# Splitting the K and V page fetches of a decoder step between SP's queue and the Activation queue

## The chip, the core and the metric

The kernel runs on one core of a Trainium2 chip. Its engines are TensorE (PE in the rows; PEld is its weight load), VectorE (DVE), ScalarE (ACT), GpSimd (POOL) and SyncE (SP). Each has an instruction stream of its own; they meet through semaphores. Transfers between the chip's memory and the core are issued by SP, ScalarE or GpSimd and carried by the core's 16 DMA engines. The metric is device time in microseconds (us) of one execution of the whole kernel.

## The reference

One inference step of a decoder layer for 256 prompt tokens and 8 sample tokens, all in 32-bit floats:

```python
q_sb, k_sb, v_sb, q_mem, p_rw, g_sb, g_mem, g_rw = _split(x @ w_in, IN_SPLITS)
o_sb  = sb_mix(q_sb, k_sb, v_sb, sb_bias)          # stick-breaking attention, 8 heads of 64
o_mem = _mem_attend(q_mem, mem_k, mem_v)           # cross-attention, 4 heads of 128, 256 memory tokens
o_rw, shift, wkv = _rwkv7(p_rw, shift0, wkv0, ...) # RWKV-7, 8 heads of 64
merged = sigmoid(g_sb)*(o_sb @ w_sb_o) + sigmoid(g_mem)*(o_mem @ w_mem_o) + sigmoid(g_rw)*(o_rw @ w_rw_o)
h = LN(alpha*x + merged @ w_out);  y = LN(alpha*h + MoE(h))   # top 4 of 32 experts
```

A sample token attends to 2048 past positions. Its keys and values lie in a pool of 160 pages of 128 positions (512 features, 256 KB a page), and a page table says which 16 pages belong to each of the 8 samples. So 128 K pages and 128 V pages are fetched, each from an address that is only known when the table has been read.

## The kernel before, in words

The instruction streams are written out by hand, one function per engine, with explicit semaphore waits; the order in each function is the order on that engine.

**The ring of slabs.** Everything that the work before the experts reads from memory in bulk passes through `ring`, four slots of 16 KB per partition (2 MB each). `phase1_stream` (lines 57 to 68) gives the order: a slab of the input projection (`win`, 512 columns), then two K slabs, then the next `win`, and so on to `win` 7; the two halves of the memory projection (`mkv`) with K 14 and K 15 between; sixteen V slabs, with two gate slabs among the last ones; then the memory caches, the output projections, more gates. A K or V slab holds eight pages, half a sample. Slab n goes to slot n mod 4. `last_reader` (lines 384 to 403) names the event that frees a slot: for a `win` slab the last product of its four feature tiles, for a K slab VectorE's reduction (`k_used`), for two V slabs the value product of their sample (`pv`).

**SP** (lines 440 to 519) walks the stream: it waits for the last reader of the slab four places earlier and issues the load. `win`, `gate` and `mkv` slabs are one DMA of 2 MB. For a K or V slab SP issues eight DMAs (lines 472 to 476), and before each it reads the page number from the table in SBUF into a register (`value_load`, line 474). A slab's consumer waits in `arrived` (lines 371 to 378) until the slot's semaphore `page{s}_landed` has counted all eight.

**TensorE** transposes the tokens, then takes the `win` slabs in order: chunk c is four feature tiles `p` of 8 matmuls each (lines 724 to 753). Before chunk 2 it transposes the memory tokens (`memT`), the parameters and the shift state (lines 725 to 739), and before each chunk from the first on it broadcasts a sample's query (`qb`, line 742) for VectorE. PSUM has eight banks; `psum_plan` fixes which result uses which, and TensorE waits until the last result in a bank has been copied out. Then come the memory projection (`mk`, `mv`), transposes for the outputs, and the sums of the stick-breaking weights.

**VectorE** multiplies each K slab by the broadcast query (line 1567) and reduces it to logits (line 1573): two passes over the slab.

**ScalarE** (lines 1311 to 1546) copies results out of PSUM with `move`: half of the token transposes, all of `memT` and the feature tiles `p` (lines 1321 to 1329), then `mk`, `mv`, the transposed outputs. After that it computes exponentials and logarithms: for the samples (lines 1346 to 1351), for four pairs of heads of the prompt (lines 1353 to 1362, loop variable g4), and the softmax of four memory heads (lines 1373 to 1383, loop variable h). An exponential after a logarithm needs another function table, loaded by an instruction of its own just before it. In each g4 step TensorE also multiplies one sample's V slabs (`sample_values`, lines 831 to 845), and again in each h step, where pieces of the gate and output products (`branches`) fill the gaps.

**The experts** run last: sixteen pairs, each with twelve 2 MB weight loads that SP issues as a ring of six buffers comes free (lines 491 to 513).

Of the kernel before, what the change touches and what calls it, by code (L numbers as in the profile page):

```python
# [23 lines left out]
KT = D // P  # L24
# [6 lines left out]
N_PAGES = 160  # L31
# [10 lines left out]
RING = 4  # L42
# [189 lines left out]
def build(nc, A, O):  # L232
# [6 lines left out]
    with ctx:  # L239
# [131 lines left out]
        def arrived(eng, name):  # L371
            s = slot_of[name][0]
            if name in page_count:
                eng.wait_ge(sem(f"page{s}_landed"), page_count[name])
            elif name in mem_count:
                eng.wait_ge(sem(f"mem{s}_landed"), mem_count[name])
            else:
                eng.wait_ge(landed[s], landed_count[name])
# [28 lines left out]
        for s in range(RING):  # L407
            np_so_far = nm_so_far = 0
            for name in stream:
                if slot_of[name][0] == s and name[0] in ("K", "V"):  # L410
                    np_so_far += 16 * 8
                    page_count[name] = np_so_far
                if slot_of[name][0] == s and name[0] in ("mK", "mV"):
                    nm_so_far += 16 * 4
                    mem_count[name] = nm_so_far
# [17 lines left out]
        def freed_by(name):  # L433
            return free[G.where[name][0]]

        col = lambda i: pcol[:, i:i + 1]
        block = ctx.enter_context(nc.Block())

# [2 lines left out]
        def _(sp):  # L441
# [1 line left out]
            sp.dma_start(pages[:], A["page_table"].rearrange("b n -> (b n)").unsqueeze(0)).then_inc(sem("pages_in"), 16)  # L443
            win = A["w_in"][0].rearrange("(k p) n -> p k n", p=P)
            mkv = A["w_mem_kv"][0].rearrange("(k p) n -> p k n", p=P)
            kc = A["cache_sb_k"][0].rearrange("g p h d -> g p (h d)")
            vc = A["cache_sb_v"][0].rearrange("g p h d -> g p (h d)")
            mkc = A["cache_mem_k"][0].rearrange("b (m p) h d -> p b m (h d)", p=P)
            mvc = A["cache_mem_v"][0].rearrange("b (m p) h d -> p b m (h d)", p=P)
            wo = [A[n][0].rearrange("(k p) n -> p k n", p=P) for n in ("w_sb_o", "w_mem_o", "w_rw_o")]  # L450
# [2 lines left out]
            for n, name in enumerate(stream):  # L453
# [9 lines left out]
                elif name[0] == "gate":  # L463
                    c0 = GATE0 + 1024 * name[1] + 512 * name[2]
                    sp.dma_start(d8, win[:, :, c0:c0 + 512]).then_inc(landed[s], 16)
                elif name[0] == "mkv":
                    c0 = 512 * name[1]
                    sp.dma_start(d8, mkv[:, :, c0:c0 + 512]).then_inc(landed[s], 16)
                elif name[0] in ("K", "V"):

                    src = kc if name[0] == "K" else vc
                    for j in range(8):
                        at = 8 * name[1] + j
                        page = sp.value_load(pages[0:1, at:at + 1], min_val=0, max_val=N_PAGES - 1)  # L474
                        sp.dma_start(d8[:, j, :], src[bass.ds(page, 1), :, :].rearrange("g p n -> p (g n)")).then_inc(  # L475
                            sem(f"page{s}_landed"), 16)
                elif name[0] in ("mK", "mV"):
                    src = mkc if name[0] == "mK" else mvc
                    for b in range(4):
                        sp.dma_start(dst.rearrange("p (b m n) -> p b m n", b=4, m=2)[:, b], src[:, 4 * name[1] + b]).then_inc(  # L480
                            sem(f"mem{s}_landed"), 16)
                elif name[0] == "wo":
                    sp.dma_start(dst.rearrange("p (k n) -> p k n", k=4), wo[name[1]]).then_inc(landed[s], 16)
                else:
                    sp.dma_start(dst.rearrange("p (k n) -> p k n", k=4),
                                 wout[:, 4 * name[1]:4 * name[1] + 4, :]).then_inc(landed[s], 16)
# [825 lines left out]
        def _(act):  # L1312
# [5 lines left out]
                act.activation(dst, src_of(b), func, **k).then_inc(freed_by(name), 1)  # L1318


            for k in range(0, KT, 2):
                move(("xT", k), xT[:, k, :], lambda b: b[:, 0:T])
            for ft in range(FT):
                if ft == 8:
                    for k in range(KT):
                        move(("memT", k), memT[:, k, 0:NP_TOK], lambda b: b[:, 0:NP_TOK])
# [2 lines left out]
                move(("p", ft), pT[:, ft, :], lambda b: b[:, 0:T])  # L1329

            gone(act, "params")
            for h in range(MH):
                move(("mk", h), mkT[:, h, :], lambda b: b[:, 0:NP_TOK])
            for tt in range(2):
                move(("mv", tt), mvtok[:, tt, :], lambda b: b[:, :])
            for tt, (t0, rows) in enumerate(TOK):
# [6 lines left out]
                move(("shift_out", j), shout[0:9, 512 * j:512 * j + w], lambda b: b[0:9, 0:w])  # L1343


            act.wait_ge(sem("negabs_s"), 1)
            link(act.activation(sa_, sa_, ACT.Exp))
            act.activation(sa_, sa_, ACT.Ln, bias=1.0).then_inc(sem("ln_s"), 1)
            act.wait_ge(sem("arg_s"), 2)
            zsf = zs[:].rearrange("p b n h -> p (b n h)")  # L1350
            act.activation(zsf, sa_, ACT.Exp).then_inc(sem("w_s"), 1)

            for g4 in range(4):
# [3 lines left out]
                act.wait_ge(sem("negabs_p"), g4 + 1)  # L1357
                link(act.activation(np_, np_, ACT.Exp))
                act.activation(np_, np_, ACT.Ln, bias=1.0).then_inc(sem("ln_p"), 1)  # L1359
                act.wait_ge(sem("arg_p"), g4 + 1)  # L1360
                act.activation(wp_, zp, ACT.Exp).then_inc(sem("exp_p"), 1)
                move(("so", g4), pT[:, Q0 + g4, 0:256], lambda b: b[:, 0:256])
# [10 lines left out]
            for h in range(MH):  # L1373
# [4 lines left out]
                                         bias=mst[:, 2 + qt:3 + qt], accum_out=mst[:, 4 + qt:5 + qt])  # L1378
                ins.then_inc(freed_by(("mz", h)), 1)
                gate_sums(0, (2 * h,))  # L1380
                move(("mpT", h), mpT.rearrange("p a b -> p (a b)"), lambda b: b[:, :])
                gate_sums(0, (2 * h + 1,))
                move(("mo", h), pT[:, MQ0 + h, 0:256], lambda b: b[:, 0:256])

            move("so_s", orow[0:NB, :], lambda b: b[0:NB, :])
# [646 lines left out]
```

## Time and profile before

| | us |
|---|---|
| three runs | 1788.75, 1793.08, 1792.41 |
| median of the runs | 1792.41 |
| profiled execution, its own time | 1782.31 |
| its span, first to last instruction | 1780.6 |
| busy TensorE / VectorE / ScalarE in the span | 1555.6 / 600.4 / 279.8 |
| mean granted clock of TensorE, as a share of the full one | 0.945 |

Times in the rows count from the start of the span. A row names the engine, the line of the kernel, the operation and the tile written and read (`ring<-in_cache_sb_k`: from the K pool into the ring). SPq and ACTq are the instruction queues of SP and ScalarE, whose register and DMA instructions are not counted as busy. A releaser in brackets is what ended the idle time before an instruction. The DMA share is the mean busy share of the 16 DMA engines.

### The profile page before, as it was taken

To read this page: it belongs to the slowest core of one execution; us is meant where nothing else is said; L and a number is where in the kernel's file an instruction comes from. 1 tells how busy PE (TensorE), PEld (TensorE's weight loads), DVE (VectorE), ACT (ScalarE), POOL (GpSimd) and SP (SyncE) were. 2 spreads that over 40 slices of the span, in tenths; PEclk is the share of its full clock that TensorE was granted. 3 is DMA by queue.
4 is the path that set the end of the run, shared out by engine and by line. 5 is a ranking of instruction groups with operands and counts; after the bars stand their busy time and mean duration, and the time that the engine had idled before them with its cause. 6 is when DMAs were issued, how large, how long until landed. Compare 5 with 4: busy or idle time off the path is not lost.

```text
span 1780.6 us, 20951 instructions
## 1 busy us (share of the span) xinstructions
PE 1555.6 (87%) x7762; PEld 816.1 (46%) x7762; DVE 600.4 (34%) x888; ACT 279.8 (16%) x538; POOL 111.4 (6%) x157
## 2 busy tenths in 40 slices
PE   7877857778898897889999999999999999999993
PEld 5766523455687775444333433333333333333331
DVE  2778633146634445431122112212121221112124
ACT  1100143113311111211011101110111111011102
POOL 7000000002033112000000000000000000000000
PEclk9889878888989998889999999999999999999997
DMA  8788788776311014539999999999999999999991
GB/s 298 233 289 266 271 263 270 251 263 189 119 24 48 4 45 166 204 138 410 410 410 409 410 410 410 409 409 410 410 410 409 410 410 410 409 409 410 410 410 50
DMA packets 165690, 533.84 MB, mean 300 GB/s; under 512 B 8592, under 2 KB 9675, under 8 KB 165603
## 3 DMA queue, kind: packets, MB, share of 16 engines
q1 hardware_dynamic: 161874, 521.17, 76.7%
q0 software_dynamic: 3760, 11.96, 2.5%
q8 instruction: 31, 0.51, 0.1%
q14 instruction: 25, 0.20, 0.0%
HBM read 528.65 MB, written 4.46 MB: 299 GB/s over the span
## 4 chain that ended last, share of the span: by engine, by line
PE 64%; DMA 19%; DVE 6%; issue 4%; SPq 4%; ACT 2%; DVEq 0%; ACTq 0%; POOL 0%
PE bank L705 62%; DMA projT<-in_w_gate_up 16%; DMA ring<-in_w_in 2%; PE bank L706 2%; SPq L474 2%; SPq L475 2%; DMA ring<-in_w_mem_kv 1%; DVE ring L1656 1%; DVE arena L1658 0%; ACT memT L1513 0%; DVE arena L1773 0%; DVE arena L1775 0%; DVE arena L1774 0%; ACT arena L1318 0%; ACT L1359 0%
## 5 line engine op out<-in xcount | busy, mean ns | idle before, releaser
L705 PE MATMUL bank<-arena 128*128 128x128 f32 (+9 forms) x2172 | 364.0, 355 | 55.3 <-DMA projT<-in_w_gate_up 17.1
L705 PEld LDWEIGHTS bank<-arena 128*128 128x128 f32 (+3 forms) x2172 | 241.1, 183 | 184.9 <-issue 105.5
L705 PE MATMUL bank<-projT,ring 128*128 128x264 f32 x1056 | 266.5, 409 | 42.4 <-DMA ring<-in_w_in 33.5
L705 PE MATMUL bank<-ring,memT 128*64 128x512 f32 (+2 forms) x1152 | 278.5, 596 | 16.3 <-ACT memT L1513 15.1
L705 PEld LDWEIGHTS bank<-projT,ring 128*128 128x128 f32 x1056 | 207.9, 202 | 90.4 <-DMA ring<-in_w_in 30.6
L705 PE MATMUL bank<-projT 128*64 128x512 f32 (+1 forms) x1056 | 238.2, 591 | 2.9 <-DMA projT<-in_w_gate_up 2.9
L705 PE MATMUL bank<-ring,projT 128*64 128x512 f32 x1024 | 232.2, 595 | 1.4
L1952 DVE TENSOR_SCALAR arena<-bank 128x256 f32<-128x256 f32 x64 | 27.2, 425 | 504.5 <-PE bank L705 504.5
L705 PEld LDWEIGHTS bank<-ring,memT 128*64 128x64 f32 (+2 forms) x1152 | 88.2, 140 | 169.3 <-issue 143.0
L705 PEld LDWEIGHTS bank<-projT 128*64 128x64 f32 (+1 forms) x1056 | 75.2, 140 | 139.1 <-issue 132.8
L705 PEld LDWEIGHTS bank<-ring,projT 128*64 128x64 f32 x1024 | 70.7, 137 | 146.5 <-issue 142.5
L1942 DVE TENSOR_TENSOR arena<-arena,bank 128x512 f32<-128x512 f32 x64 | 44.0, 688 | 204.4 <-PE bank L705 204.4
L1567 DVE TENSOR_TENSOR ring<-ring,bank 128x4096 f32<-128x4096 f32 x16 | 70.7, 4418 | 54.5 <-DMA ring<-in_cache_sb_k 33.6
L706 PE MATMUL bank<-ident,arena 128*128 128x128 f32 (+4 forms) x386 | 68.9, 296 | 22.3 <-DMA arena<-in_x_sample 8.0
L706 PEld LDWEIGHTS bank<-ident,arena 128*128 128x128 f32 (+4 forms) x386 | 42.0, 147 | 97.5 <-issue 85.2
L1318 ACT ACTIVATE arena<-bank 128x512 f32<-128x512 f32 (+7 forms) x98 | 47.6, 513 | 215.5 <-PE bank L705 171.3
L1509 ACT ACTIVATE arena<-arena 128x256 f32<-128x256 f32 x64 | 26.6, 416 | 341.3 <-DVE arena L1952 341.3
L1573 DVE TENSOR_REDUCE sample_logits<-ring 128x64 f32<-128x4096 f32 x16 | 70.7, 4420 | 0.6
L1318 ACT ACTIVATE projT<-bank 128x264 f32<-128x264 f32 (+2 forms) x68 | 26.0, 384 | 257.1 <-PE bank L705 245.6
L684 POOL DMA_DIRECT2D out_y_sample<-arena x1 | 0.5, 507 | 1010.7 <-DVE arena L1853 1010.7
L1513 ACT ACTIVATE memT<-bank 128x256 f32<-128x256 f32 x64 | 24.6, 384 | 233.1 <-PE bank L706 233.1
L705 PE MATMUL bank<-ring,sample_logits 128*32 128x512 f32 x256 | 31.7, 636 | 8.1 <-DMA ring<-in_cache_sb_v 7.9
(269 smaller groups left out, 911.8 us busy)
## 6 DMA issues: line engine op xcount, KB each, us to landing
ring<-in_w_gate_up SPq DMA_DIRECT2D x64, 2048.0 KB, 23.3
projT<-in_w_gate_up SPq DMA_DIRECT2D x64, 2048.0 KB, 23.2
ring<-in_w_down SPq DMA_DIRECT2D x64, 2048.0 KB, 23.4
ring<-in_cache_sb_k SPq DMA_DIRECT2D x128, 256.0 KB, 3.3
ring<-in_cache_sb_v SPq DMA_DIRECT2D x128, 256.0 KB, 3.0
ring<-in_w_in SPq DMA_DIRECT2D x13, 2048.0 KB, 9.4
ring<-in_w_mem_kv SPq DMA_DIRECT2D x2, 2048.0 KB, 11.4
ring<-in_cache_mem_k SPq DMA_DIRECT2D x8, 512.0 KB, 6.1
```

Of the source, the lines that this page charges most:

```text
L474: page = sp.value_load(pages[0:1, at:at + 1], min_val=0, max_val=N_PAGES - 1)
L475: sp.dma_start(d8[:, j, :], src[bass.ds(page, 1), :, :].rearrange("g p n -> p (g n)")).then_inc(sem(f"page{s}_landed"), 16)
L705: mm = lambda out, l, r, first, last, **k: pe.matmul(out, l, r, start=first, stop=last, **k)
L706: tr = lambda out, src, rows=P: pe.transpose(out, src, ident[0:rows, 0:rows])
L1318: act.activation(dst, src_of(b), func, **k).then_inc(freed_by(name), 1)
L1509: act.activation(sg[u % 2], gb[u % 2], ACT.Sigmoid, scale=SWA).then_inc(sem("sg_ready"), 1)
L1513: act.activation(hT[u // 2][u % 2], bank[6][:, 0:256], ACT.Copy).then_inc(sem("hT_ready"), 1)
L1567: prod_ = tt_(k, k, q[:, :].unsqueeze(1).to_broadcast([P, 8, W5]), ALU.mult)
L1573: v.tensor_reduce(zs[:, b_, 8 * half:8 * half + 8, :], slot(name).rearrange("p (n h d) -> p n h d", n=8, h=SBH), AX.X, ALU.add).then_inc(s ...
L1656: tt_(k, k, q[:, :].unsqueeze(1).to_broadcast([P, 2, W5]), ALU.mult).then_inc(freed_by(("mqb", b_)), 1)
L1942: tt_(yacc[:, tt, c], yacc[:, tt, c], bank[b][:, :], ALU.add).then_inc(sem("scatter_added"), 1)
L1952: ts(g_, chunk[:, 0:512:2], LIMIT, None, ALU.min).then_inc(sem("g_ready"), 1)
```

## The change

The eight fetches of a K or V slab are split: SP issues pages 0 to 3 and counts them on `page{s}_landed`, ScalarE issues pages 4 to 7 and counts them on `act_page{s}_landed`. A consumer waits for both counts. ScalarE waits for the slot's last reader itself. Its fetches stand at written-out places in its stream: K 0 and 1 at the very start, K 2i and 2i+1 before it copies the tiles of chunk i+1 (K 2 and 3 thus before the copies of `memT`), K 14 and 15 around the copies of `mk`, V 0 to 3 around the sample's exponential and logarithm, two V slabs in each g4 step (one in the last) between logarithm and exponential, and V 11 to 15 between the copies of the memory heads.

```diff
@@ arrived
             if name in page_count:
                 eng.wait_ge(sem(f"page{s}_landed"), page_count[name])
+                eng.wait_ge(sem(f"act_page{s}_landed"), page_count[name])
...
-                    np_so_far += 16 * 8
+                    np_so_far += 16 * 4
...
+        def fetch_pages(eng, name, first, landed_sem):
+
+            src = kc if name[0] == "K" else vc
+            dst = slot(name).rearrange("p (k n) -> p k n", k=KT)
+            for j in range(first, first + 4):
+                at = 8 * name[1] + j
+                page = eng.value_load(pages[0:1, at:at + 1], min_val=0, max_val=N_PAGES - 1)
+                eng.dma_start(dst[:, j, :], src[bass.ds(page, 1), :, :].rearrange("g p n -> p (g n)")).then_inc(
+                    sem(landed_sem), 16)
...
@@ SP
-                    src = kc if name[0] == "K" else vc
-                    for j in range(8):
-                        at = 8 * name[1] + j
-                        page = sp.value_load(pages[0:1, at:at + 1], min_val=0, max_val=N_PAGES - 1)
-                        sp.dma_start(d8[:, j, :], src[bass.ds(page, 1), :, :].rearrange("g p n -> p (g n)")).then_inc(
-                            sem(f"page{s}_landed"), 16)
+                    fetch_pages(sp, name, 0, f"page{s}_landed")
...
@@ ScalarE
+            def second_half(name):
+
+                n = stream.index(name)
+                if n >= RING:
+                    act.wait_ge(*last_reader(stream[n - RING]))
+                fetch_pages(act, name, 4, f"act_page{slot_of[name][0]}_landed")
+
+            act.wait_ge(sem("pages_in"), 16)
+            second_half(("K", 0))
+            second_half(("K", 1))
             for k in range(0, KT, 2):
                 move(("xT", k), xT[:, k, :], lambda b: b[:, 0:T])
             for ft in range(FT):
+                if ft % 4 == 0 and ft >= 8:
+                    second_half(("K", ft // 2 - 2))
+                    second_half(("K", ft // 2 - 1))
                 if ft == 8:
                     for k in range(KT):
                         move(("memT", k), memT[:, k, 0:NP_TOK], lambda b: b[:, 0:NP_TOK])
...
             gone(act, "params")
+            second_half(("K", 14))
             for h in range(MH):
                 move(("mk", h), mkT[:, h, :], lambda b: b[:, 0:NP_TOK])
+            second_half(("K", 15))
...
+            second_half(("V", 0))
+            second_half(("V", 1))
             act.wait_ge(sem("negabs_s"), 1)
             link(act.activation(sa_, sa_, ACT.Exp))
             act.activation(sa_, sa_, ACT.Ln, bias=1.0).then_inc(sem("ln_s"), 1)
+            second_half(("V", 2))
+            second_half(("V", 3))
             act.wait_ge(sem("arg_s"), 2)
...
                 act.activation(np_, np_, ACT.Ln, bias=1.0).then_inc(sem("ln_p"), 1)
+                second_half(("V", 2 * g4 + 4))
+                if g4 < 3:
+                    second_half(("V", 2 * g4 + 5))
                 act.wait_ge(sem("arg_p"), g4 + 1)
...
                 gate_sums(0, (2 * h,))
+                for i in ((11, 12), (14,), (15,), ())[h]:
+                    second_half(("V", i))
                 move(("mpT", h), mpT.rearrange("p a b -> p (a b)"), lambda b: b[:, :])
                 gate_sums(0, (2 * h + 1,))
+                if h == 1:
+                    second_half(("V", 13))
```

## Rows read from the trace of the kernel before

**Rows 1.** The page, the chain that ended last, shares of the span by line
```profile
PE bank L705 62%; DMA projT<-in_w_gate_up 16%; DMA ring<-in_w_in 2%; PE bank L706 2%; SPq L474 2%; SPq L475 2%; DMA ring<-in_w_mem_kv 1%; DVE ring L1656 1%; DVE arena L1658 0%; ACT memT L1513 0%; DVE arena L1773 0%; DVE arena L1775 0%; DVE arena L1774 0%; ACT arena L1318 0%; ACT L1359 0%
```
**Rows 2.** Windows of the expert loop: length, busy time per engine, PEclk, DMA share, GB/s
```profile
1000.00:1700.00 700.00, 668.07 (x3193) 255.25 (x3193) 137.78 (x299) 89.88 (x173) 0.00 (x0) 1.00 1.03 410
```
**Rows 3.** The chain in order of time: start us, us, what
```profile
2.08 15.85 DMA ring<-in_w_in
...
67.93 9.06 DMA ring<-in_w_in
77.03 17.52 PE bank L705 x64
95.27 0.34 SPq L475
96.37 0.34 SPq L475
...
112.57 9.40 DMA ring<-in_w_in
...
175.36 11.02 DMA ring<-in_w_mem_kv
```
**Rows 4.** Windows of a full queue and of a stretch of page issues
```profile
20.00:34.00 14.00, 14.00 (x61) 11.72 (x59) 0.00 (x0) 1.17 (x3) 11.70 (x31) 1.00 1.05 386
...
98.00:112.00 14.00, 14.00 (x67) 12.02 (x66) 7.49 (x3) 1.49 (x4) 0.00 (x0) 1.00 0.74 234
```
**Rows 5.** Timeline of TensorE: start us, us, engine, line, operation, count, idle before
```profile
55.19 14.41 PE L705 MATMUL bank<-projT,ring 128*128 128x264 f32 x64
...
239.95 3.64 PE L705 MATMUL bank<-ring,sample_logits 128*32 128x512 f32 x32 [0.21 <-ACT sample_logits L1351]
...
316.63 1.03 PE L705 MATMUL bank<-arena 128*128 128x256 f32 x4
...
342.46 3.64 PE L705 MATMUL bank<-ring,sample_logits 128*32 128x512 f32 x16 [7.88 <-DMA ring<-in_cache_sb_v]
350.08 6.82 PE L705 MATMUL bank<-projT,ring 128*128 128x264 f32 x16 [3.98 <-DMA ring<-in_w_in]
```
**Rows 6.** The page's groups, VectorE on K slabs: busy and mean ns, idle before
```profile
L1567 DVE TENSOR_TENSOR ring<-ring,bank 128x4096 f32<-128x4096 f32 x16 | 70.7, 4418 | 54.5 <-DMA ring<-in_cache_sb_k 33.6
...
L1573 DVE TENSOR_REDUCE sample_logits<-ring 128x64 f32<-128x4096 f32 x16 | 70.7, 4420 | 0.6
```
**Rows 7.** Instructions of a line: SP, ScalarE, VectorE load one flag; ns, starts
```profile
L515 SPq TENSOR_LOAD <-overflow x1: 278/278/278, 1722.5 to 1722.5; - x1
...
L1538 ACTq TENSOR_LOAD <-overflow x1: 485/485/485, 1748.5 to 1748.5; - x1
...
L1972 DVEq TENSOR_LOAD <-overflow x1: 549/549/549, 1736.2 to 1736.2; - x1
```
**Rows 8.** Instructions of line 1528, ScalarE's last copy before that load
```profile
L1528 ACT ACTIVATE arena<-bank x16: 589/589/589, 836.7 to 1749.5; 64x512 f32<-64x512 f32 x16
```
**Rows 9.** Line 475, SP's page fetches, from issue to landing
```profile
DMA to landing us min/median/max: 2.4/3.1/20.8
```
**Rows 10.** Line 465, SP's gate slabs, from issue to landing
```profile
DMA to landing us min/median/max: 7.7/8.1/10.4
```
**Rows 11.** Timeline of ScalarE: start us, us, engine, line, operation, count, idle before
```profile
223.20 1.04 ACT L1347 ACTIVATE arena<-arena 128x1024 f32<-128x1024 f32 x1
...
238.84 1.06 ACT L1351 ACTIVATE sample_logits<-arena 128x1024 f32<-128x1024 f32 x1 [10.94 <-DVEq L1601]
...
244.98 1.28 ACT L1361 ACT_TABLE_LOAD   x1
251.76 0.84 ACT L1361 ACTIVATE arena<-arena 128x768 f32<-128x768 f32 x1 [5.49 <-DVE arena L1635]
...
311.68 0.39 ACT L1318 ACTIVATE projT<-bank 128x264 f32<-128x264 f32 x1 [5.38 <-PE bank L705]
312.12 0.60 ACT L1318 ACTIVATE arena<-bank 128x512 f32<-128x512 f32 x1
```

More of the change, by code:

```diff
@@ L434, in freed_by @@
             return free[G.where[name][0]]
+        kc = A["cache_sb_k"][0].rearrange("g p h d -> g p (h d)")
+        vc = A["cache_sb_v"][0].rearrange("g p h d -> g p (h d)")
+        def fetch_pages(eng, name, first, landed_sem):
[6 more added lines that the diff above has]
+                    sem(landed_sem), 16)
         col = lambda i: pcol[:, i:i + 1]
@@ L445, in _ @@
             mkv = A["w_mem_kv"][0].rearrange("(k p) n -> p k n", p=P)
-            kc = A["cache_sb_k"][0].rearrange("g p h d -> g p (h d)")
-            vc = A["cache_sb_v"][0].rearrange("g p h d -> g p (h d)")
             mkc = A["cache_mem_k"][0].rearrange("b (m p) h d -> p b m (h d)", p=P)
```

## Prediction

> **What bounds the kernel now.** I read the page's chain of waits first. The largest single line is the matrix product; behind it stand the expert weights and, at 2% each, SP's lines 474 and 475, the register load and the issue of a K or V page [rows 1]. Then the windows: from 1000 to 1700 us the DMA engines move 410 GB/s at a full share [rows 2]. The expert loop lives on weights; its loads go out as TensorE uses chunks up, so it starts when the work before it ends and takes the same time afterwards. What the first 400 us win or lose reaches the end whole.
>
> In those 400 us the chain of waits shows SP issuing page after page, at 95.27, 96.37 and so on, 1.10 us apart, sixteen of them before the next weight slab at 112.57 [rows 3]. The window of that stretch shows 234 GB/s at a DMA share of 0.74, which is 262 KB in 1.12 us; with a full queue, from 20 to 34 us, the same engines move 386 [rows 4]. So the page stretches are limited by SP's issue, not by transfer. What waits for it is the weight slab behind the pages: issued at 67.93, it lands 9.06 us later, and TensorE, which has idled meanwhile, starts on it at 77.03 and takes 17.52 us [rows 3] for what took 14.41 at 55.19 [rows 5]. VectorE needs 4.42 + 4.42 us per K slab [rows 6]; 8.84 is what eight issues take. Two slabs, 17.7 us, are the floor per weight chunk; two chunks take 44.6 us now (67.93 to 112.57), 22.3 each [rows 3].
>
> **What the change does, part by part.** 128 of the 256 fetches leave SP for ScalarE's queue; none is added. They are in order there, so each counts where a copy or an exponential stands behind it.
>
> The price of one on ScalarE is in no row. A fetch loads the page number into a register, works out the address and issues; on SP 1.10 us. The nearest row is the register load that the engines do of one flag: 278 ns on SP, 485 on ScalarE, 549 on VectorE [rows 7]. ScalarE's is 0.21 longer, so I take 1.31 us: 5.2 for four, 10.5 for eight. The ends are SP's 1.10 and, with VectorE's load, 1.38. The Trainium skill (DMA: Bandwidth & Descriptors, section Latency and other measured facts) gives about 600 ns for such a load, which no run here shows; by that, 1.43 and some 6 us more in the sum.
>
> Does ScalarE's work cover them? In the last pass the flag's load starts at 1748.5, one copy before the copy that starts at 1749.5 [rows 7, 8]: fetches may overtake work that is already released, but they wait behind any that is not, and everything later waits behind them.
>
> *Start.* ScalarE's eight fetches go out from 2.1 us, beside the first weight slab (2.1 MB) and GpSimd's loads. The slab lands after 15.85 us, at 17.9 [rows 3], while two queues share the engines. With three, SP's third of 386 GB/s [rows 4] is 129, 16.3 us for 2.1 MB; with about 3 us for issue and completion (a lone page takes 2.4 in all, [rows 9]) the slab lands near 21.4: +3.5. Bounds: 0, if SP's queue keeps its share, and 5.4, if ScalarE's 2.1 MB come first.
>
> *Fetches before the memory copies.* Slabs K 2 and 3 are fetched when tile 7 is done, in front of the eight copies of the memory tokens. TensorE needs those, then parameters and a query broadcast, before its chunk at 55.19 [rows 5]. It waits 10.2 us longer (10.5 less the overlap with the copy before). Its chunk, 14.4 us long, then ends at 55.19 + 3.5 + 10.2 + 14.4 + 1.2 = 84.5, the 1.2 an estimate for a chunk after idling, less than the 3.1 us that the chunk at 77.03 lost so. Before, the end was 69.6, but a wait for weights followed until 77.0 and now does not.
>
> *Chunk loop.* K 4 is issued then; its second half is out after 5.2 us and landed 2.4 later (the shortest landing, [rows 9]): 92.1. From here loads take 6.3 MB / 386 GB/s = 16.3 us per chunk, VectorE 17.7, so VectorE sets the pace: K 4 to 11 are 8 x 8.84 = 70.7 us, to 162.8. K 11 frees the slot of the memory projection's weights; a slab lands at best in 7.7 us [rows 10]: 170.5, against 186.4, where the wait that began at 175.36 ends [rows 3]. SP's sixteen issues become eight, 9 us, and cost nothing as VectorE covers them. Without that cover (340 GB/s with both queues mixed: 18.5 us a chunk) four chunks lose 3 us.
>
> *Before the sample's exponential.* From 186.4 to the exponential at 223.20 are 36.8 us of products, transposes and copies [rows 3, 11]. V 0 and 1 now stand before it: eight fetches, 10.5, of which 0.9 run while the last copies do. 170.5 + 36.8 + 9.6 = 216.9: **-6.3 us**. V 2 and 3 stand behind the logarithm, where ScalarE waits for VectorE's running sums until 238.84 [rows 11]: 10.5 and a table load from about 226 end before it and cost nothing.
>
> *Four head pairs.* In each, ScalarE loads a table behind the logarithm, at 244.98, and waits until the exponential at 251.76 [rows 11]. The fetches wait for the value product, done at 239.95 + 3.64 = 243.6 [rows 5], take 10.5, and the 1.28 us table load, hidden now, comes behind them: 255.4, +3.6. Three pairs have eight: **+11**. The fourth has four, 5.2 + 1.28, and fits.
>
> *Four memory heads.* Head 0 fetches V 11 and 12 between the copy at 311.68 and that at 312.12 [rows 11]; TensorE needs the latter at 316.63 [rows 5]. 311.5 + 10.5 + 0.6 = 322.6, +6.0; head 1 with four adds 0.9. Against this, TensorE waits 7.88 us for V 13 and 3.98 for the gate slab behind it [rows 5]. SP issues V 13 in 4.5 us less, so the gate slab leaves 4.5 earlier and lands in the median 8.1 instead of some 10.1 [rows 10]: 6.9 - 4.5 - 2.0 = **+0.4** (up to +2.5 if it still takes 10).
>
> **Sum:** -6.3 + 11 + 0.4 = +5.1 us. The profiled execution took 1782.3, of which 1780.6 is the span, so 1787.4; the median of the runs is 1792.4, 0.6% higher, and the forecast on that footing is **1797.5 us**. Of the fetches on ScalarE some 48 lie on the path (8 before the copies, 4 for K 4, 8 before the exponential, 24 in the pairs, 4 late), so 0.1 us in the price of one is 4.8 us in the end.
>
> **Rivals.** *ScalarE fetches at SP's pace.* At 1.10 us the same places cost 48 x 0.21 = 10.1 less, and the 1.2 after idling shrinks as TensorE idles less: -5.0 to -6.2, **1787 us**, faster; without the start's delay 1783. The sum turns at 1.20 us; from 1.10 down the gain can be measured. For it: one load of one flag is a thin sample, and the rest of a fetch is the same work on either sequencer. Against: the flag's load, the only one ScalarE does, was long on both computing engines shown and short on SP. Chance 0.36.
>
> *The DMA engines are the bound.* If a page costs them its 1.1 us whoever issues it, the chunk loop stays at 22.3 us, and only delays remain: 3.5 + 10.2 less the 6.5 us wait of TensorE that absorbs part, 9.6, 11 and 0.4: about +28, **1820 us**. Against it are 386 GB/s with pages in the queue and the share of 0.74 in page stretches [rows 4]; for it only that 0.74 is high for 234 GB/s. The Trainium skill (DMA: Bandwidth & Descriptors, section Issuing engines are not separate DMA queues) speaks for this: all queues run on the same sixteen engines, and a second issuer saves only sequencer time, usually small beside the transfer. By the rows it is not small here: 1.10 us of issue against 0.68 of transfer at 386 GB/s. Chance 0.1.
>
> *It does not do what it says:* the second halves come so late that slabs land as before; gains and waits cancel within 3 us, **1793 us**. The waits on readers stand at the same events as SP's, which speaks against. Chance 0.08.
>
> **How the numbers follow.** The forecast's case has 0.46. Its spread: -3.5 (no delay at the start) to +3.4 (1.38 us a fetch), +3 (slower mixed loads), +2 (gate slab), +3 (TensorE slower after longer idling in the pairs). The range takes in the rival at 1783 below and the forecast's bounds up to 1810 above; the 1820 case is left out: 1782 to 1810. A measurement of this kernel tells 0.3%, 5.4 us, from no change. Faster by more: 0.24 of the first rival and 0.07 of the forecast's low side, 0.31. Slower by more: 0.30 of the forecast, 0.1 of the second rival, 0.02 else, 0.42. Within: 0.27.
>
> **What would show it.** Right: page issues on ScalarE about 1.3 us apart; the chunk at 55.19 about 14 us later; from K 4 on VectorE without waits and the memory weights there by about 170; the sample's exponential near 217; each of three pairs 3.6 us longer; the wait for V 13 halved. Wrong: issues 1.1 apart, page stretches still at 240 GB/s, fetches that slip past a copy still waiting for its semaphore (then head 0 costs little), or a table load that stays ahead of the fetches (1.28 less per pair). The sign hangs on the price of one fetch.

## The result and the profile after

| | before | changed |
|---|---|---|
| median of four runs, us | 1790.58 (1787.13 to 1793.08) | 1813.35 (1811.98 to 1816.19) |
| profiled execution: its time, its span, us | 1782.31, 1780.6 | 1812.79, 1811.1 |
| mean granted clock | 0.945 | 0.938 |

The ratio is 1.0135, 95% interval 1.0115 to 1.0154: **22.8 us slower by the medians**, 30.5 by the profiled spans, since the profiled execution of the kernel before lies 8.3 us under its median. Forecast were 1797.5 and a range that ends at 1810, from three of the four runs before (median 1792.41).

The price of a fetch is read first, since the forecast hung on it. Instructions of the changed kernel's line 446 (the register load) and of line 447 (the issue):

```profile
L446 ACTq TENSOR_LOAD <-pages x128: 275/282/1419, 2.1 to 384.3; - x128
...
L446 SPq TENSOR_LOAD <-pages x128: 263/269/1347, 3.2 to 377.0; - x128
```

ScalarE loads a page number in 282 ns in the median, SP in 269. The fetches of K 2 and 3 stand 1.03 to 1.08 us apart in the chain below, which shows three of the eight: less than SP's 1.10, and far from the 1.31 of the forecast. By the prediction's own sum this should have made the kernel faster than forecast. The chain of waits of the changed kernel in order of time (start us, us, what) shows what did not:

```profile
2.08 22.34 DMA ring<-in_w_in
...
57.16 0.37 ACTq L447
58.24 0.36 ACTq L447
...
64.54 0.34 ACTq L447
64.93 2.05 ACT memT L1324 x7
...
94.60 12.44 DMA ring<-in_w_in
107.08 17.46 PE bank L711 x64
...
125.62 0.34 SPq L447
...
133.65 12.79 DMA ring<-in_w_in
...
172.55 15.32 DMA ring<-in_w_mem_kv
187.91 15.88 PE bank L711 x64
...
207.68 5.25 DMA ring<-in_cache_sb_k
```

Set this beside [rows 3]. The first weight slab takes 22.34 us instead of 15.85. Eight fetches of ScalarE then stand in the chain itself, ahead of the copies of `memT`. From there on the links between chunks are SP's page issues and the weight slab behind them again. The issues are eight instead of sixteen, but each slab is slower than before: 12.4, 12.8 and 15.3 us from issue to landing where [rows 3] has 9.06, 9.40 and 11.02. The slab of the memory projection was to land at 170.5; it lands at 187.9, 1.5 us *later* than before.

Windows of the changed kernel around these landings (length, busy time per engine, PEclk, DMA share, GB/s):

```profile
86.00:107.00 21.00, 15.88 (x79) 13.61 (x77) 13.75 (x4) 1.73 (x5) 0.00 (x0) 0.98 0.95 332
...
126.00:147.00 21.00, 15.07 (x71) 12.88 (x70) 17.69 (x5) 1.45 (x4) 0.00 (x0) 0.92 1.02 366
147.00:172.00 25.00, 24.92 (x112) 20.99 (x110) 22.50 (x6) 2.06 (x6) 0.00 (x0) 0.93 0.71 242
172.00:188.00 16.00, 0.09 (x1) 0.09 (x1) 13.15 (x3) 0.17 (x1) 0.00 (x0) 0.58 1.05 389
```

While a slab is awaited the DMA engines are full (0.95 to 1.05); between such stretches they are less so (0.71, 0.81), while SP waits for the readers of the ring's slots. The pages no longer come in at SP's pace; they come in a burst with the slab: 16 us at 389 GB/s are 6.2 MB, about the slab and two whole K slabs. From issue to landing a K page takes 6.3 us (ScalarE's) and 6.5 (SP's) in the median, 3.3 before. VectorE's timeline shows what that does to the pages themselves (in brackets the idle time before):

```profile
95.92 4.42 DVE L1599 TENSOR_TENSOR ring<-ring,bank 128x4096 f32<-128x4096 f32 x1 [7.21 <-DMA ring<-in_cache_sb_k]
...
134.38 4.42 DVE L1599 TENSOR_TENSOR ring<-ring,bank 128x4096 f32<-128x4096 f32 x1 [3.24 <-DMA ring<-in_cache_sb_k]
...
174.82 4.42 DVE L1599 TENSOR_TENSOR ring<-ring,bank 128x4096 f32<-128x4096 f32 x1 [5.22 <-DMA ring<-in_cache_sb_k]
...
213.02 4.42 DVE L1599 TENSOR_TENSOR ring<-ring,bank 128x4096 f32<-128x4096 f32 x1 [11.77 <-DMA ring<-in_cache_sb_k]
```

These are K 4, 8, 12 and 15. VectorE was to work without waits from K 4 on. K 15 is late for another reason: its second half is issued only behind the copies of `mk` (the chain's last lines above).

ScalarE's timeline from the outputs to the first pair answers to [rows 11]:

```profile
222.91 1.80 ACT L1324 ACTIVATE arena<-bank 9x512 f32<-9x512 f32 x4 [0.96 <-PE bank L712]
225.18 11.92 ACTq L447 DMA_DIRECT2D ring<-in_cache_sb_v  x8
237.15 1.06 ACT L1370 ACTIVATE arena<-arena 128x1024 f32<-128x1024 f32 x1 [12.43 <-issue]
...
239.94 6.59 ACTq L447 DMA_DIRECT2D ring<-in_cache_sb_v  x7
246.56 1.28 ACT L1376 ACT_TABLE_LOAD   x1 [5.98 <-issue]
252.27 1.06 ACT L1376 ACTIVATE sample_logits<-arena 128x1024 f32<-128x1024 f32 x1 [4.43 <-DVEq L1633]
...
257.75 8.03 ACTq L447 DMA_DIRECT2D ring<-in_cache_sb_v  x8
265.81 1.28 ACT L1389 ACT_TABLE_LOAD   x1 [7.43 <-issue]
267.10 0.84 ACT L1389 ACTIVATE arena<-arena 128x768 f32<-128x768 f32 x1
```

The sample's exponential starts at 237.15, 13.95 us late instead of 6.3 early, behind eight fetches of V 0 and 1. V 2 and 3 end in time: ScalarE still waits 4.43 us for VectorE at 252.27. In the pair the table load stands behind the fetches and the exponential follows it at once.

### The profile page after: what moved, and what is told of

Read it like the earlier page. It is cut to its first block, busy times and chain, and to the rows that moved or that the text cites. A ratio compares the mean times of both kernels' runs of the same rounds, so it can differ in the third digit from the quotient of the medians.

```text
span 1811.1 us, 20970 instructions
## 1 busy us (share of the span) xinstructions
PE 1563.4 (86%) x7762; PEld 818.5 (45%) x7762; DVE 599.6 (33%) x888; ACT 279.6 (15%) x538; POOL 111.8 (6%) x157
## 4 chain that ended last, share of the span: by engine, by line
PE 64%; DMA 20%; DVE 6%; issue 4%; ACTq 2%; ACT 2%; SPq 1%; DVEq 0%; POOL 0%
PE bank L711 61%; DMA projT<-in_w_gate_up 15%; DMA ring<-in_w_in 3%; PE bank L712 2%; ACTq L446 1%; ACTq L447 1%; DMA ring<-in_w_mem_kv 1%; SPq L446 1%; SPq L447 1%; DVE ring L1688 1%; DVE arena L1690 0%; ACT memT L1545 0%; DVE arena L1805 0%; DVE arena L1807 0%; DVE arena L1806 0%
## 5 line engine op out<-in xcount | busy, mean ns | idle before, releaser
L711 PE MATMUL bank<-arena 128*128 128x128 f32 (+9 forms) x2172 | 368.6, 359 | 69.0 <-DVE arena L1641 18.4
L711 PE MATMUL bank<-ring,memT 128*64 128x512 f32 (+2 forms) x1152 | 278.5, 596 | 16.3 <-ACT memT L1545 15.1
L711 PE MATMUL bank<-projT,ring 128*128 128x264 f32 x1056 | 261.6, 404 | 31.2 <-DMA ring<-in_w_in 22.3
L711 PEld LDWEIGHTS bank<-ring,memT 128*64 128x64 f32 (+2 forms) x1152 | 88.0, 140 | 169.6 <-issue 143.2
L711 PE MATMUL bank<-ring,sample_logits 128*32 128x512 f32 x256 | 36.7, 717 | 7.4 <-DMA ring<-in_cache_sb_v 7.1
```

The costliest lines, as they stand in the source:

```text
L711: mm = lambda out, l, r, first, last, **k: pe.matmul(out, l, r, start=first, stop=last, **k)
```

## Experiments

Most kernels below differ in which slabs are split. The common edit on top of the changed kernel (the counts on both semaphores follow it, and only a split slab's consumer waits on the second):

```diff
+        SPLIT = [("K", i) for i in range(0, 16)]
...
-                    np_so_far += 16 * 4
+                    np_so_far += 16 * (4 if name in SPLIT else 8)
...
-                    fetch_pages(sp, name, 0, f"page{s}_landed")
+                    fetch_pages(sp, name, 0, f"page{s}_landed", 4 if name in SPLIT else 8)
...
             def second_half(name):
 
+                if name not in SPLIT:
+                    return
```

All results in one place; "weights" is when TensorE starts on the memory projection's slab, "exp" the start of the sample's exponential, "mem" VectorE's start on the memory caches, all in us of the profiled execution, then its span; the ratio is to the kernel before, which was run anew with the experiments (medians 1789.26 and 1789.31).

| kernel | weights | exp | mem | span | median | ratio (95%) |
|---|---|---|---|---|---|---|
| before | 186.43 | 223.20 | 379.60 | 1780.6 | | |
| changed | 187.91 | 237.15 | 404.98 | 1811.1 | 1813.35 | 1.0135 (1.0115 to 1.0154) |
| K 0 to 15 | 186.20 | 224.02 | 382.60 | 1782.2 | 1785.71 | 0.9988 (0.9964 to 1.0012) |
| V 0 to 15 | 186.06 | 234.96 | 403.72 | 1808.6 | 1810.63 | 1.0131 (1.0100 to 1.0162) |
| K 4 to 13 | 173.65 | 209.06 | 368.03 | 1770.3 | 1772.26 | 0.9915 (0.9885 to 0.9945) |
| changed, narrow pages | 172.06 | 221.23 | 388.66 | 1788.7 | 1800.85 | 1.0078 (1.0047 to 1.0108) |
| K 0 to 13 | 184.38 | 220.08 | 379.41 | 1779.9 | 1784.24 | 0.9982 (0.9965 to 0.9998) |
| K 4 to 15 | 175.79 | 213.00 | 370.77 | 1770.6 | 1772.32 | 0.9905 (0.9871 to 0.9939) |
| slabs by GpSimd | 176.27 | 212.05 | 367.41 | 1771.3 | 1774.51 | 0.9921 (0.9898 to 0.9944) |
| slabs by GpSimd, K 4 to 13 | 176.32 | 213.14 | 367.79 | 1776.0 | 1776.82 | 0.9925 (0.9897 to 0.9952) |
| before, narrow pages | 182.28 | 219.03 | 375.46 | 1776.3 | 1782.26 | 0.9958 (0.9939 to 0.9978) |
| K 0, 1, 4 to 13 | 178.85 | 214.09 | 372.45 | 1778.2 | 1778.08 | 0.9927 (0.9900 to 0.9954) |
| V in the gaps only | 186.02 | 222.47 | 379.92 | 1780.0 | 1782.77 | 0.9982 (0.9960 to 1.0003) |
| K 4 to 13, four V, gates by GpSimd | 169.45 | 206.07 | 363.94 | 1773.3 | 1769.32 | 0.9883 (0.9861 to 0.9905) |

**K alone, V alone, the inner K alone.** `SPLIT` holds K 0 to 15, then V 0 to 15, then K 4 to 13.

> All V slabs go back to SP whole; the K split stays. Places theory (a fetch on ScalarE costs its own time wherever a needed copy or exponential stands behind it): the changed kernel's sample exponential starts at 237.2 behind eight V fetches that took 11.9 us, the pairs then lose 8 us and the memory heads 4. Without them the exponential comes near 225 and the pairs and heads run as before: 24 us less than the changed kernel, 0 to +6 us over the kernel before, 1791 to 1797. Rival (most of the loss is made earlier, by late weights, and the V places only fill waits that are there anyway): less than 10 us of the loss goes, 1803 or more.

> All K slabs go back to SP whole; the V split stays. Places theory: the first 200 us run as before and the exponential comes 11 to 12 us late, the pairs lose 8, the heads 4: +20 to +25, 1811 to 1816, as slow as the changed kernel. Rival (the V part is absorbed by waits for V 13 and the gate slab, 7.9 and 4.0 us, and the loss is the K part's): +5 to +10, 1796 to 1801.

> Only K 4 to 13 are split; K 0 to 3, K 14 and 15 and all V slabs are fetched by SP whole, so no fetch stands in front of the memory copies, the copies of mk or an exponential. Theory of shared transfers (two queues of pages fill the DMA engines beside the weight slab, which lands 12.4 to 15.3 us after its issue instead of 9 to 11, so a chunk takes 19.5 us): the chunk that ends at 69.6 before ends there again, four chunks win about 2 us each, the memory weights land 3 to 7 us earlier than the 186.4 of before: 1784 to 1788, a gain of 3 to 7. Rival, the prediction's own (VectorE's 17.7 us a chunk sets the pace and the memory weights land 7.7 us behind K 11): they land near 160, 15 us or more are won, 1776 or less. Rival (the loop gains nothing at all): 1790.6.

Measured: the K part alone costs nothing that can be told (1785.7, faster than the 1791 to 1797 expected). The V part alone costs 21.4 us, nearly all of the loss; its 1810.6 lies just under the 1811 to 1816 expected. And the K part hides two opposite things. Without the fetches at its two ends it gains 17.0 us by the medians, 10.3 by the spans of the profiled executions (that of the kernel before was a fast one, as said above). By the time that is what the prediction's own version asks for, and more than the 3 to 7 of the other; but the weights come at 173.65, not near 160, and VectorE still waits for K 4, 6 and 10. The chain shows the slab:

```profile
160.57 4.43 DVE sample_logits L1611
165.02 8.59 DMA ring<-in_w_mem_kv
173.65 29.36 PE bank L715 x96
```

It leaves directly behind K 11 and lands in 8.59 us; SP and ScalarE issued their last page of K 13 at 160.6 and 160.3. In the changed kernel K 11 is used up at 169.6, and the slab leaves at 172.55 behind SP's pages of K 12 and 13.

**Half the page traffic, same issues.** Each page of K 4 to 13 transfers the first 256 of its 512 columns; VectorE reads what the slot held in the others.

```diff
+        NARROW = [("K", i) for i in range(4, 14)]
...
-                eng.dma_start(dst[:, j, :], src[bass.ds(page, 1), :, :].rearrange("g p n -> p (g n)")).then_inc(
+                cols = 256 if name in NARROW else 512
+                eng.dma_start(dst[:, j, 0:cols], src[bass.ds(page, 1), :, 0:cols].rearrange("g p n -> p (g n)")).then_inc(
```

> The changed kernel with only the first 256 of 512 columns of each page of K 4 to 13 transferred, by the same number of fetches in the same places: the issue costs the same, the traffic of the pages is half (the other columns keep what the slot held). Theory of shared transfers: the weight slabs land 8 to 10 us after their issue instead of 12.4 to 15.3, VectorE loses its waits of 7.2, 3.2 and 5.2 us, the memory weights land by 178 instead of 187.9, and the end comes 8 to 14 us earlier than the changed kernel's: 1799 to 1805. Rival (the memory weights are late because of SP's order and ScalarE's places, not of the traffic): they land within 3 us of 187.9 and the end moves less than 4 us.

The same edit on the kernel before (SP issues all eight pages):

> The kernel before with only the first 256 of 512 columns of each page of K 4 to 13 transferred, all by SP in sixteen issues per chunk as before. Reading of the prediction (the kernel before is bound in this stretch by SP's issue, not by transfer): the weight slab still waits behind sixteen issues, the memory weights land within 4 us of 186.4, the end is within 5 us of the kernel before, 1784 to 1794. Rival (transfers bind it as they bind the changed kernel, where the narrow pages gave 12.5 us): the memory weights land 8 us or more earlier, the end at 1782 or less.

The changed kernel takes 1800.9 us with half the page traffic, within the 1799 to 1805 expected. Its memory weights come 15.9 us earlier (187.91 to 172.06), those of the kernel before 4.2 (186.43 to 182.28). Chain of the first, then VectorE's only two waits for K pages from 60 to 205 us (timeline):

```profile
157.31 4.43 DVE sample_logits L1608
161.76 10.26 DMA ring<-in_w_mem_kv
```

```profile
91.39 4.42 DVE L1602 TENSOR_TENSOR ring<-ring,bank 128x4096 f32<-128x4096 f32 x1 [4.06 <-DMA ring<-in_cache_sb_k]
197.34 4.42 DVE L1602 TENSOR_TENSOR ring<-ring,bank 128x4096 f32<-128x4096 f32 x1 [9.26 <-DMA ring<-in_cache_sb_k]
```

K 11 is used up at 161.7, where the prediction had 162.8: its loop paced by VectorE exists, but only at half the traffic. The second expectation was missed by little: the kernel before gains 4.2 us at the weights, 4.3 in the span and 7 by the medians, so transfers bind it in part, beside SP's issue.

**The ends of the K part.** `SPLIT` is K 0 to 13, K 4 to 15, and K 0, 1 and 4 to 13.

> K 0 to 13 are split, K 14, K 15 and all V slabs are SP's whole: the K-only kernel without the two fetches around the copies of mk. Theory that the early places cost the K part its gain (TensorE is 15.6 us behind when the first chunk after the memory copies is done, and catches up only as fast as the ring turns): the sample's exponential stays within 3 us of the K-only kernel's 224.0 and the end within 4 us of its 1785.7. Rival (the late K 15, whose second half is issued at 204.5 behind the copies of mk, costs it): the exponential comes by 214 and the end near 1775.

> K 4 to 15 are split, K 0 to 3 and all V slabs are SP's whole. Theory that the early places cost the K part its gain: the exponential stays within 4 us of the 209.1 of the kernel with K 4 to 13 split, the end within 5 us of its 1772.3. Rival (the late K 15): the exponential comes 8 us or more later than 209.1, the end at 1780 or more.

> K 0 and 1 are split in addition to K 4 to 13; K 2 and 3, K 14 and 15 and all V slabs are SP's whole. Theory that the start's fetches are lost time: the first weight slab lands 5 to 6 us later, TensorE is 5 to 6 us later at the end of its first three chunks and gets at most half back in the ring: 1774 to 1779. Rival (the ring takes it back): within 2 us of the 1772.3 of the kernel with K 4 to 13 alone, which leaves the whole early loss, 12 us, to the fetches of K 2 and 3 before the memory copies.

The second expectation holds, the third too; the first by the time (1784.2), while its exponential is 3.9 us off instead of 3. The exponential's start gives the price of each place: K 0 and 1 at the start 214.09 - 209.06 = 5.0 us; K 2 and 3 before the memory copies 220.08 - 214.09 = 6.0; K 14 and 15 around the copies of `mk` 224.02 - 220.08 = 3.9, and again 213.00 - 209.06 = 3.9 without the early places. By the medians the first two are 5.8 and 6.2, and the last nothing that can be told (1785.7 against 1784.2, 1772.3 against 1772.3). So the early places cost the K part its gain; the late K 15 was a small part. The start's row in the chain of K 0, 1 and 4 to 13:

```profile
2.08 21.21 DMA ring<-in_w_in
```

**Another way to take the slab out from behind the pages.** SP keeps all pages; GpSimd issues the weight slabs from the fourth on, each as soon as its slot's reader is done, on a semaphore of its own per slot. Then the same with K 4 to 13 split.

```diff
+        POOL_SLABS = [("win", i) for i in range(3, 8)] + [("mkv", 0), ("mkv", 1)] + [("gate", 0, 0), ("gate", 0, 1)]
...
@@ SP
             for n, name in enumerate(stream):
+                if name in POOL_SLABS:
+                    continue
...
@@ GpSimd
+            def slab(name):
...
+                g.wait_ge(*last_reader(stream[n - RING]))
+                g.dma_start(slot(name).rearrange("p (k n) -> p k n", k=KT)[:, :, 0:w], src[:, :, c0:c0 + w]).then_inc(sem(f"pool{s}_landed"), 16)
```

> The kernel before (SP fetches all pages, ScalarE none), but the weight slabs from the fourth on (win 3 to 7, the two of the memory projection, the first two gate slabs) are issued by GpSimd, idle between 35 us and the first outputs, as soon as their slot's reader is done. Theory that the weight slab's place behind sixteen issues of SP is what the kernel before pays for: win 3 leaves near 54 instead of 67.9, the wait of 9 us for it goes, chunks follow at VectorE's 17.7 us, the memory weights are there 15 to 20 us before 186.4, and the end comes at 1765 to 1775. Rival (shared transfers: a slab that shares the engines with pages lands late whoever issues it, 12 us or more after its issue, and the loop keeps its 20 to 22 us a chunk): 1783 to 1791.

> The same with K 4 to 13 split between SP and ScalarE as well. If SP's sixteen issues (17.6 us a chunk) are as fast as VectorE needs them, the split adds nothing: within 4 us of the kernel with the slabs on GpSimd alone. If SP's issue still sets the pace: 5 us or more faster than that. If the pages of two queues then delay the slabs: slower than that by 3 us or more.

Slabs by GpSimd: 1774.5, in the first expectation, but the memory weights come 10.2 us earlier, not 15 to 20. Its chain:

```profile
131.47 6.78 DMA ring<-in_cache_sb_k
138.27 4.43 DVE ring L1624
...
165.00 11.23 DMA ring<-in_w_mem_kv
176.27 29.74 PE bank L734 x96
```

Now VectorE waits for pages and the slab takes 11.2 us. With the split added, the weights come at the same 176.3 and the median is 2.3 us higher: nothing added. Three different ways of issuing (K 4 to 13 on ScalarE, slabs on GpSimd, both) end within 5 us of each other. So behind SP's issue lies another limit that they share. I take it to be the ring of four slots together with the DMA engines, whose share is 0.93 with the slabs on GpSimd and 0.87 with both from 90 to 150 us; that is not shown, as no run has a deeper ring.

**V where ScalarE idles.** V 0 and 1 are fetched behind the logarithm of the samples instead of before the exponential, one V slab instead of two per head pair; the other V slabs and all K are SP's.

```diff
+        SPLIT = [("V", i) for i in (0, 1, 4, 6, 8, 10)]
...
-            second_half(("V", 0))
-            second_half(("V", 1))
             act.wait_ge(sem("negabs_s"), 1)
             link(act.activation(sa_, sa_, ACT.Exp))
             act.activation(sa_, sa_, ACT.Ln, bias=1.0).then_inc(sem("ln_s"), 1)
-            second_half(("V", 2))
-            second_half(("V", 3))
+            second_half(("V", 0))
+            second_half(("V", 1))
```

> All K slabs are SP's whole. Of V, 0 and 1 are split with ScalarE's fetches moved behind the logarithm (where ScalarE waits some 12 us for VectorE), and V 4, 6, 8 and 10 with four fetches in each head pair; the others are SP's whole. Places theory (a fetch costs only what sticks out of ScalarE's idle gap): the exponential of the samples and the pairs run as before, the wait of 7.9 us for V 13 shrinks since SP has 24 fetches less: 1782 to 1791. Rival (a fetch costs its time on ScalarE wherever it stands: 64 fetches cost 21 us, so 24 cost 8): 1796 or more.

1782.8, in the expectation of the places theory: 24 fetches, and no loss that can be told. The eight of V 0 and 1 just fit: behind them ScalarE waits 0.37 us for VectorE. ScalarE's timeline in the second pair shows why four fit where eight did not:

```profile
261.54 2.49 ACTq L451 DMA_DIRECT2D ring<-in_cache_sb_v  x3
264.06 1.28 ACT L1393 ACT_TABLE_LOAD   x1 [2.74 <-issue]
268.04 0.84 ACT L1393 ACTIVATE arena<-arena 128x768 f32<-128x768 f32 x1 [2.70 <-DVE arena L1671]
```

ScalarE still waits 2.70 us for VectorE after them. The wait for V 13 did not shrink (7.73 us).

**The version that the runs point to.** `SPLIT` is K 4 to 13 and V 4, 6, 8, 10; `POOL_SLABS` holds the two gate slabs alone.

> K 4 to 13 split, and one V slab of each head pair (V 4, 6, 8, 10), so that only four fetches stand between a logarithm and its exponential; the first two gate slabs are issued by GpSimd; all other slabs are SP's whole. If four fetches fit in the 5.5 us that ScalarE waits in a pair, the pairs cost nothing, SP is no longer behind with V 13 (a wait of 8.2 us with K 4 to 13 alone) and the gate slab (4.0 us): 1758 to 1768. If the place costs whatever the count: 1772 or more.

1769.3 us, ratio 0.9883 (0.9861 to 0.9905): the lowest median here, 20 us under that of the kernel before, and just past the slow end of its expectation. It is not told apart from K 4 to 13 alone (1772.3), as the two intervals overlap. The pairs cost nothing (ScalarE still waits 2.0 to 2.7 us for VectorE in each) and the wait for the gate slab is gone (3.25 us for a later V slab stand in its place), but not that for V 13, in TensorE's timeline:

```profile
328.91 3.47 PE L734 MATMUL bank<-ring,sample_logits 128*32 128x512 f32 x16 [7.37 <-DMA ring<-in_cache_sb_v]
```

SP had not fallen behind: in this trace it waits 5.6 us for TensorE and starts on V 13 at 317.1, when the last product on the first gate slab frees the slot; eight issues and the landing then take until 328.9. That part of the expectation was wrong.

## Why the prediction was wrong, step by step

**The step that failed is the chunk loop**: "From here loads take 6.3 MB / 386 GB/s = 16.3 us per chunk, VectorE 17.7, so VectorE sets the pace", and with it the memory weights at 170.5. They came at 187.9, 17.4 us later, in three parts that the trace separates. K 4 began 3.8 us later than forecast (95.9; 1.4 of it since the chunk before ended later) and K 8 waited 3.2, so K 11 ended at 169.6 instead of 162.8: 6.8. The slab left at 172.55, behind SP's pages of K 12 and 13, not at once: 3.0. It took 15.3 us instead of the best 7.7: 7.6.

I had put two bounds together that did not hold at once: the mean rate of a full queue (386 GB/s), and the shortest landing of a page (2.4) and of a slab (7.7). The loads of a chunk are not spread over it. They can leave only when slots come free, then the pages of both queues and the slab share the engines, and the slab, which TensorE needs first, lands with the burst. With the traffic alone halved, K 11 ended at 161.7: the transfers made the difference. My allowance for them was 3 us (340 GB/s).

Nor did SP's eight issues "cost nothing as VectorE covers them". In the chain they stand between a chunk and the slab behind them: two chunks take 12.5 us of landing (from 94.60), 18.5 of TensorE's chunk and its waits (from 107.08) and 8.0 of issues (from 125.62), 39.0 in all, where VectorE needs 35.4. Before they took 9.1 + 18.2 + 17.3 = 44.6 [rows 3], so 3.4 of the 9.3 us that the issues gave went to the slower landing.

**The cost of the early places** was right in size where it arises: the end of the delayed chunk came at 85.9 (forecast 84.5), though the start cost 6.3 us where the forecast had 3.5 and a bound of 5.4. What failed is that the loop was to win it back. It did so only in part: 11.0 of these us are still there at the exponential (5.0 and 6.0 above).

**Before the sample's exponential**: from the weights to it 49.2 us instead of 46.4. ScalarE's last copy ends at 224.71, 36.8 us behind the weights, as before; what the late K 15 holds up there (0.96) had been made up. From the copy to the exponential are 12.4 us instead of 9.6: the 2.8 are the fetches, which were slow there (below). Together with the 17.4 this makes +13.95 out of -6.3.

**V 2 and 3 hidden, the four pairs**: right in mechanism, with the price too high: eight fetches took 7.7 to 8.0 us in a pair, not 10.5. The exponential of the fourth pair is 8.1 us later than that of the samples' weights was (21.5 - 13.4; forecast 11), the fourth pair itself adds nothing. The table load stands behind the fetches, as forecast.

**The memory heads**: 3.9 instead of 0.4 (25.4 - 21.5 at VectorE's start on the memory caches). Heads 0 and 1 cost 5.3 and 1.4 us, as forecast (6.9 together); the return in head 2 was 4.9, not 6.5: the waits for V 13 and the gate slab are still 6.25 and 1.86 us after 7.88 and 3.98 [rows 5], and the product behind them is 1.2 us shorter (5.66 after 6.82). The gate slab left earlier but took 10.7 us to land, not 8.1. Another 2.0 came before and after them. TensorE's timeline of the changed kernel:

```profile
370.02 3.64 PE L711 MATMUL bank<-ring,sample_logits 128*32 128x512 f32 x16 [6.25 <-DMA ring<-in_cache_sb_v]
375.53 5.66 PE L711 MATMUL bank<-projT,ring 128*128 128x264 f32 x16 [1.86 <-DMA ring<-in_w_in]
```

**After that** another 5.1 us appear in the span that no step had; by the medians there is nothing more to explain (22.8 in all). Most stand in one stretch in which both kernels do the same work, at another granted clock (PEclk in these windows of before, then of the changed kernel):

```profile
541.00:552.00 11.00, 11.00 (x96) 9.13 (x95) 5.23 (x11) 1.86 (x4) 2.21 (x2) 1.00 0.01 1
```

```profile
567.00:582.00 15.00, 15.00 (x92) 12.17 (x91) 4.89 (x9) 1.97 (x4) 2.26 (x2) 0.66 0.01 1
```

TensorE comes out of the same wait of 1.4 us in both. Before, the granted clock then stays at 1.00; in the changed kernel it is 0.50, the lower of two levels (1.2 of 2.4 GHz), from 568 to 576. It goes with no single part of the change: TensorE's 40 products at the start of that stretch take 8.65 us there and 8.46 to 8.77 in V 0 to 15, in the changed kernel with narrow pages, in the slabs by GpSimd with K 4 to 13 and in the last version, 5.19 in the nine others. From VectorE's start on the memory caches to the end the kernels take 1399.6 us (K 0 to 15) to 1409.4 (the last version), the changed one 1406.1 and with narrow pages 1400.0. So the 5.1 are no cost of the change that can be told. Why the clock falls there was not tried.

**The sum by places**, at VectorE's start on the memory caches, each from two kernels that differ in it: K 4 to 13 -11.6; K 0 to 3 and K 14, 15 +14.6 (382.60 - 368.03); V +22.4 (404.98 - 382.60); together +25.4.

**The rivals.** I wrote that the sign hangs on the price of one fetch. The first rival's price came true (1.05 us) and the time went the other way, so this was wrong: the price was never the scarce thing. That the forecast missed by only 16 us is luck: with the right price my sum gives the rival's 1787, 26 us off. "The DMA engines are the bound", 1820 us, had 0.1 and was nearest. Its mechanism holds by half: two chunks take 39.0 us now (94.60 to 133.65) against 44.6 [rows 3], so issue did bind before; and transfers bind right behind it. I had weighed it by the mean rate of a window when the rate was not what a late slab depends on.

The rule of the Trainium skill (DMA: Bandwidth & Descriptors, section Issuing engines are not separate DMA queues) is that a second issuer saves only sequencer time, usually small beside the transfer. The trace agrees that both queues' transfers share the 16 engines, full at 0.95 to 1.05. These pages are not the usual case: 1.10 us of issue stand against 0.68 of transfer at 386 GB/s, and a second issuer for K 4 to 13 gained 17 us of 1789. For a register load the Trainium skill (DMA: Bandwidth & Descriptors, section Latency and other measured facts) has about 600 ns as the floor. This kernel's loads are shorter: 282 ns in the median on ScalarE and 269 on SP.

## What to carry to other kernels

A queue that is bound by its issue is mended by a second issuer only up to the next limit; look at what the transfers will do when they all leave at once, and take a late slab's landing from a full stretch, never from the shortest row. Move work onto another engine's in-order stream only where that engine has a measured gap for it: 24 fetches in gaps cost nothing that can be told, 64 at this change's places 21 us. Where a change gives with one part and takes with another, build the parts alone: the inner K slabs were worth 17 us that the whole hid.

## What was not expected of the hardware

ScalarE's register loads are about as fast as SP's, 282 against 269 ns in the median. The flag's load at 485 ns [rows 7] was long because it was ScalarE's first of that execution, while SP's at 278 came after 256 others. In the changed kernel ScalarE's first page load takes 475 ns and SP's 481, and the same flag's load, now behind 128 others, takes 280:

```profile
L1570 ACTq TENSOR_LOAD <-overflow x1: 280/280/280, 1778.9 to 1778.9; - x1
```

With the slabs on GpSimd, where ScalarE fetches no page, it takes 487; with K 4 to 13 split ScalarE's first load comes at 70.2 us and takes 475. So the row that set the price in the prediction compared a first load with a later one.

In one stretch the loads are several times longer, on both queues. The changed kernel's loads from 223 to 234 us:

```profile
L446 ACTq TENSOR_LOAD <-pages x6: 702/1055/1419, 224.0 to 233.1; - x6
```

This is when GpSimd writes the first outputs (its issues run from 221.6 to 227.3), and it moves with them: with the slabs on GpSimd the outputs are issued from 210.1 on and SP's loads are slow from 211.6 to 220.9:

```profile
L452 SPq TENSOR_LOAD <-pages x6: 572/946/1365, 211.6 to 220.9; - x6
```

The kernel before has the same on SP between 222 and 231. That it is these writes was seen only by their moving together; leaving them out was not tried.
